# Sparse expert layer: expert down products behind their own unit's activation from the seventh unit on

## The diff under test

`SOON` falls from 35 (38 units less three) to 6. It stands in the loops of PE, DVE and POOL and sets from which unit on a unit's own down products, its results and their scatter follow right behind its own activation. In the round of unit 6 both `finish(5)` and `finish(6)` run.

```diff
-SOON = len(UNITS) - 3
+SOON = 6
```

## What the kernel has to compute

```python
def swiglu(x, wg, wu, wd):
    return (jax.nn.silu(x @ wg) * (x @ wu)) @ wd

def routed_experts(h, idx, wts, w_gate, w_up, w_down):      # 64 experts, 1024 -> 256 -> 1024
    ...
    def block(args):                                        # the tokens of one expert
        tok, w, e = args
        y = swiglu(h[tok], w_gate[e], w_up[e], w_down[e])
        return y * w[:, None]
    ...

def moe_ffn(h, ...):
    ...
    routed = routed_experts(hf, idx, wts.astype(h.dtype), w_gate, w_up, w_down)
    shared = swiglu(hf, sw_gate, sw_up, sw_down)
    return (routed + shared).reshape(B, T, D)
```

## Baseline

| What | Value |
|---|---|
| Time, median of 3 runs (lowest to highest) | 2575.64 us (2570.58 to 2576.49) |
| Profiled execution: its own time, its span | 2576.88 us, 2574.9 us |
| PE busy, share of the span | 2390.2 us, 93% |
| DVE busy, ACT busy, POOL busy | 1260.0, 647.3, 723.0 us |
| First and last gate or up product of the experts | 1975.6 us, 2539.0 us |
| DMA traffic, mean over the span | 404.94 MB, 157 GB/s |
| DMA traffic from 2060 to 2500 us | 179.82 MB, 409 GB/s |

### Profiler output for the unedited kernel

How to read it: one execution, slowest core, us unless ns; L and a number is a source line. 1 busy time by engine, 2 the same in 40 slices (tenths; PEclk the granted TensorE clock), 3 DMA queues, 4 the chain that set the end, 5 groups by cost and what they waited for, 6 DMA issues and landing times. The chain is left out here.

```text
span 2574.9 us, 36591 instructions
## 1 busy us (share of the span) xinstructions
PE 2390.2 (93%) x13399; PEld 1530.6 (59%) x13399; DVE 1260.0 (49%) x2740; ACT 647.3 (25%) x1299; POOL 723.0 (28%) x749
## 2 busy tenths in 40 slices
PE   8999999989999999999989989999899988987894
PEld 7546888877666548888874544555555433332331
DVE  1026877897423236666973333666633322322226
ACT  2214344311333221211013553333122111110111
POOL 3016778764000014544552100111121111111110
PEclk9999999999999999999989999999989989998997
DMA  4225555441212133233213211111144999999997
GB/s 148 69 79 166 145 163 163 143 123 54 66 50 58 50 88 92 81 86 98 90 54 91 74 35 38 29 29 34 43 180 171 350 418 418 412 407 395 396 411 297
DMA packets 268496, 404.94 MB, mean 157 GB/s; under 512 B 13218, under 2 KB 230008, under 8 KB 243776
## 3 DMA queue, kind: packets, MB, share of 16 engines
q1 hardware_dynamic: 253120, 366.18, 40.4%
q0 software_dynamic: 13904, 34.43, 4.0%
q10 hardware_dynamic: 1328, 2.38, 0.2%
HBM read 393.05 MB, written 24.56 MB: 162 GB/s over the span
## 5 line engine op out<-in xcount | busy, mean ns | idle before, releaser
L1860 PE MATMUL bank<-bring 128*32 128x512 f32 (+2 forms) x704 | 242.6, 625 | 18.2 <-issue 17.2
L1114 PE MATMUL bank<-ysq 128*128 128x256 f32 x960 | 214.5, 380 | 0.0
L1114 PEld LDWEIGHTS bank<-ysq 128*128 128x128 f32 x960 | 183.4, 191 | 24.8
L773 POOL TENSOR_TENSOR ysq<-ysq 128x512 f32<-128x512 f32 x23 | 29.4, 1276 | 486.8 <-ACT ysq L1955 430.0
L3055 DVE TENSOR_TENSOR xT<-bank,xT 128x128 f32<-128x128 f32 x76 | 18.7, 286 | 270.7 <-ACT xT L2356 270.6
L1114 PE MATMUL bank<-hT,bring 128*128 128x256 f32 x640 | 146.5, 383 | 3.0 <-issue 3.0
L1860 PE MATMUL bank<-ysq,bring 128*64 128x512 f32 (+2 forms) x320 | 128.0, 645 | 17.2 <-issue 17.2
L1875 PE MATMUL bank<-bring,xT 128*32 128x512 f32 (+2 forms) x352 | 128.8, 635 | 9.8 <-DMA ysq<-exp_w_down 7.2
L1114 PEld LDWEIGHTS bank<-hT,bring 128*128 128x128 f32 x640 | 122.9, 192 | 20.5 <-issue 3.8
L782 POOL TENSOR_TENSOR two<-two 128x1024 f32<-128x1024 f32 (+2 forms) x72 | 120.2, 1670 | 45.7 <-ACT two L1975 24.8
L1860 PEld LDWEIGHTS bank<-bring 128*32 128x32 f32 (+2 forms) x704 | 73.2, 135 | 96.8 <-issue 96.2
(11 more groups left out here) (579 smaller groups left out, 4992.0 us busy)
## 6 DMA issues: line engine op xcount, KB each, us to landing
bring<-f_w_in SPq DMA_DIRECT2D x88, 512.0 KB, 5.1
bring<-exp_w_gate SPq DMA_DIRECT2D x32, 1024.0 KB, 13.7
bring<-exp_w_up SPq DMA_DIRECT2D x32, 1024.0 KB, 20.7
bring<-exp_w_down SPq DMA_DIRECT2D x32, 1024.0 KB, 23.7
two<-ada_w SPq DMA_DIRECT2D x24, 1024.0 KB, 5.2
bring<-f_w_down SPq DMA_DIRECT2D x40, 512.0 KB, 3.5
two<-exp_w_gate SPq DMA_DIRECT2D x16, 1024.0 KB, 13.9
two<-exp_w_up SPq DMA_DIRECT2D x16, 1024.0 KB, 21.7
```

What stands on the lines that cost most here:

```text
L1114: mm = pe.matmul(ps[bank][:, 256 * half:256 * half + 256], weights[:, k, :], rhs[:, k, :], start=(k == 0), stop=(k == 3))
L1860: mm = pe.matmul(ps[3][at:at + m, :].rearrange("p (m n) -> p m n", m=2), hgT[par][:, k, at:at + m], w, start=(k == 0), stop=(k == KB - 1))
```

## On the chip

Slower: a run takes 0.57% more time than it did.

The changed kernel takes 2587.63 us (median of 6 runs, 2582.69 to 2589.34), the kernel before 2570.68 us (6 runs). The ratio is 1.0057 with a 95% interval of 1.0046 to 1.0069: slower by 14.7 us (0.0057 × 2570.68), between 12 and 18; the two medians lie 17 us apart. The profiled execution took 2589.34 us, with a span of 2587.5 us.

The account below looks back on a forecast made before the run. The prediction took the expert stage to be bound by its weight loads: 2575.6 us, plus about 12 us for six turns, less about 3 us from earlier release of down buffers, gives 2585 us, range 2566 to 2612.

Parts of the forecast that it names:

- the weight loads bound the stage: Expert stage: DMA busy 0.98 to 1.01 of the time at 401 to 418 GB/s; no byte saved, so little to gain.
- the wait for the activation's copy: PE, before a unit's down products: transpose and copy of its own activation, under 1 us, disappearing in 14 us idle per stretch.
- the order of needs against the order of loads: Load queue: next unit's gate and up weights come ahead of this unit's down weights, which PE now needs first; counts more.
- 12 us lost in one-expert rounds: One-expert rounds load about 4.9 MB, 12 us; the queue runs dry some 2 us in each of six turns.
- 3 us given back: Load queue: earlier release of down buffers gives back about 3 us.
- the rounds that load two experts: Two experts' weights with the unit's rows, about 7 MB, last 17 us at 410 GB/s, so the queue stays full.
- a chain of 14 us: Landing to next load start: down products 3.6 us, gate products 8.7 us, together 12.3 us, plus about 2 us to start.
- the slow clock: PE's next gate products: 8.7 us, slow after idling 4.7 us.
- the predicted loss of 9 us: Whole kernel: net slowdown added to 2575.6 us; slower by over 0.3% was given a chance of 0.46.

## Afterwards

### Why the prediction was right in direction and its loss too small

The main cause: the stage is bound by the stream of expert weights, and the change makes this stream thinner, from 409 to 394 GB/s between 2060 and 2500 us. It does so by needing the down weights ahead of the next unit's gate and up weights, which the queue still delivers first; so the chain from a landing to the next release of loads holds the down products too. With only the order of the loads in the queue turned round, the changed kernel took 2569.7 us, ratio 0.9990 (0.9979 to 1.0001), and the loss of 14.7 us was gone.

- **That the weight loads bound the stage, and that nothing could be won:** right. The kernel before, the one with the loads turned round and the one with only a wait added, which were equally fast, moved 405 to 409 GB/s in those 440 us; the changed one moved 394, 6.26 MB less.
- **That the wait for the activation's copy costs nothing:** right. With this wait added to the old order, PE stood in it for 14.3 us, and the ratio to the kernel before was 1.0005 (0.9996 to 1.0014). Of the 14.3 us, 9 came out of PE's other waits and 5 went with a shorter busy time.
- **That the order of needs against the order of loads is what counts:** right, as the loads turned round show. The profile alone can't show it: PE idled 62 us of 440 before and 75 us after, at the down products instead of the gate products, and that says only that it waited longer for the stream.
- **The sum, 12 us lost in one-expert rounds less 3 us given back:** too small; 14.7 us (12 to 18) were lost. The prediction took the queue to run dry only in the round of a one-expert unit, some 2 us in each of six turns, and put the rounds that load two experts at nothing, with 17 us of loads against a chain of 14 us from a landing to the start of the next loads. By the rate of the stream the six one-expert rounds lost about 8 us more than in the kernel before, and the 21 rounds of two experts, the term at nothing, 8 to 9.5 us more (estimates against 420 GB/s). The chain was not mis-sized on the whole: from the first down product to the end of the next gate products it took 12.3 us in the median of 27 rounds, as predicted, but up to 15.2 us in single ones.
- **What a long chain is made of:** two things were read wrongly. The prediction put the slow clock after PE's idle wait on the gate products. In the longest cycle of the changed kernel it fell on the down products instead, which took 6.4 us and not 3.6, while the gate products behind them ran in 6.9 and not 8.7 us: 1 us more in all. And the shared products, 1.8 us in eight rounds, stand in the chain and were left out; with them moved out of it the ratio fell from 1.0057 to 1.0031. In that cycle the loads issued at 2238.73 us were those of two experts, and DMA fell to 259 GB/s around the next issue, at 2260.08 us. Why rounds of two experts with a shorter chain lose rate too stays open.
- **That earlier release of down buffers gives 3 us back:** open. The queue's wait for down products, 105 us before, is gone, and its wait for gate products grew by 95 us; no run took this gain by itself.
- **The time, 2585 us:** that it lies within 3 us of the 2587.63 us measured is in part luck. The sum started from 2575.6 us, while the kernel before took 2570.68 us beside the changed one; the predicted loss of 9 us would have come to 2580 us from there.

The Trainium skill bears on two of these. Its page "DMA: Bandwidth & Descriptors", section "Queues, rings and completion order", says that each DMA engine consumes the descriptors of a ring in their order. The runs agree with it: the down weights issued behind the gate and up weights landed 17.4 us after issue, and 13.6 us when issued ahead of them (medians). Its page "TensorE: Matmul & The Clock Gate", section "Why this matters for your kernels", warns that idle gaps between bursts of matmuls bring the clock down. Here the granted clock was 0.80 on the mean over 2240 to 2257 us, a stretch that holds a wait of 4.76 us, and 1.00 in the three read after it, up to 2277 us.

### What to carry to other kernels

When a stage is bound by its loads, look first at what releases the next load, and count what stands between a landing and that release; a reorder of compute that changes which load is needed first calls for the same turn in the order of the loads, which here was worth the whole loss. A wait added on an engine that idles for the stream was free (14.3 us of it, ratio 1.0005); work in the chain that refills the stream was not, even with the engine's total the same. The median time from issue to landing of the load that a round issues last tells how much stands in the queue: it was 24.5 us before, 17.4 us after the change, and 20.3 us with the loads turned round. And one cycle read closely is not the whole: the one read here was the longest of 27.

### What the runs showed of the hardware

The place of an idle gap decided which work paid for the slow clock. After the wait of 4.76 us for down weights, of the granted clock's two levels (1.2 and 2.4 GHz) the down products ran mostly at the lower: they took 6.4 us, against 3.6 us in the kernel before for a unit of the same shape that followed other work directly (from 2213.30 us). The gate products that came next ran at the higher, 6.9 us. In that cycle the wait for down weights cost the down products 2.8 us more than its own length; over the 27 rounds they took between 3.6 and 6.4 us.
